# Experts written out in a row, and the turned products taken between the halves of a w2 chunk

**Profile.** The page is one execution under the profiler, slowest core; times in us unless marked ns, Lnnn a source line. Parts: engine busy times, 40 slices in busy tenths (PEclk is TensorE's granted clock), DMA queues, the critical chain, the costliest instruction groups (busy, mean ns, idle before and its releaser), DMA issues. The chain is left out here.

```text
span 2181.9 us, 26849 instructions
## 1 busy us (share of the span) xinstructions
PE 2034.2 (93%) x10598; PEld 1658.5 (76%) x10598; DVE 1395.2 (64%) x1327; ACT 1165.5 (53%) x1349; POOL 205.3 (9%) x225
## 2 busy tenths in 40 slices
PE   5999888998999999899887999999999999999994
PEld 3667568997888888787666877887788878788783
DVE  3642366346422333568665888888788978888884
ACT  4211265554322222543555676777677767778773
POOL 0101106411000000125210000000000000000001
PEclk9999999999999999999988999999999999999997
DMA  8676400021673423230235999999999999999993
GB/s 339 255 283 249 173 18 1 1 98 39 204 242 98 116 78 117 91 98 1 78 117 213 372 361 359 378 379 363 343 367 381 376 337 373 361 382 368 376 367 144
DMA packets 246644, 507.11 MB, mean 232 GB/s; under 512 B 12142, under 2 KB 81063, under 8 KB 240119
## 3 DMA queue, kind: packets, MB, share of 16 engines
q1 hardware_dynamic: 242816, 491.08, 62.3%
q0 software_dynamic: 3456, 14.16, 1.7%
q10 hardware_dynamic: 247, 0.09, 0.0%
HBM read 485.34 MB, written 19.96 MB: 232 GB/s over the span
## 5 line engine op out<-in xcount | busy, mean ns | idle before, releaser
L136 DVE TENSOR_TENSOR arena_r<-arena,arena_r 128x2048 fp32r<-128x2048 f32 (+1 forms) x432 | 917.2, 2135 | 362.2 <-ACT arena_r L132 361.1
L132 ACT ACTIVATE arena_r<-arena 128x2048 fp32r<-128x2048 f32 (+1 forms) x432 | 768.4, 1791 | 335.2 <-DMA arena<-in_moe_w 245.0
L2717 PE MATMUL bank<-arena_r,gate_rows_r 128*128 128x512 f32 x896 | 351.0, 392 | 0.0
L2715 PE MATMUL bank<-arena_r,arena_r 128*128 128x512 f32 x672 | 268.2, 399 | 2.0 <-DVE arena_r L136 2.0
L141 PE MATMUL bank<-hT_r,arena_r 128*128 128x512 f32 (+3 forms) x696 | 265.3, 381 | 4.0 <-DVE catT_r L136 4.0
L142 PE MATMUL bank<-catT_r,arena_r 128*128 128x512 f32 (+3 forms) x696 | 262.9, 378 | 0.0
L143 PE MATMUL bank<-hT_r,arena_r 128*128 128x512 f32 (+3 forms) x696 | 262.9, 378 | 0.0
L2716 PE MATMUL bank<-arena_r,arena_r 128*128 128x512 f32 x672 | 262.3, 390 | 0.0
L2717 PEld LDWEIGHTS bank<-arena_r,gate_rows_r 128*128 128x128 f32 x896 | 169.1, 189 | 36.5
L2746 PE MATMUL bank<-arena_r,hT_r 128*128 128x512 f32 x448 | 178.5, 398 | 15.8 <-DVE catT_r L2839 15.5
L2747 PE MATMUL bank<-arena_r,hT_r 128*128 128x512 f32 x448 | 175.2, 391 | 0.0
(11 more groups left out here) (417 smaller groups left out, 2831.4 us busy)
## 6 DMA issues: line engine op xcount, KB each, us to landing
arena<-in_moe_w SPq DMA_DIRECT2D x336, 1024.0 KB, 6.2
gate_rows<-in_ada_w SPq DMA_DIRECT2D x40, 1024.0 KB, 7.7
arena<-in_ffn_w SPq DMA_DIRECT2D x44, 512.0 KB, 5.1
arena<-in_ev_w_in SPq DMA_DIRECT2D x14, 1024.0 KB, 5.3
arena<-in_ffn_w SPq DMA_DIRECT2D x11, 1024.0 KB, 4.8
arena<-in_od_w_in SPq DMA_DIRECT2D x9, 1024.0 KB, 5.0
arena<-in_ada_w SPq DMA_DIRECT2D x8, 1024.0 KB, 14.4
expert_rows_in<-ada_bias_rows SPq DMA_DIRECT2D x8, 1024.0 KB, 7.2
```

The source lines that it names most:

```text
L132: return act.activation(rounded(hi), v, ACT.Copy)
L136: return dve.tensor_tensor(rounded(v), v, rounded(hi).bitcast(F32), ALU.subtract)
L2715: pe.matmul(out_bank, hi, wh[:, k, :], start=(kk == 0), stop=False)
L2717: mm = pe.matmul(out_bank, lo, wh[:, k, :], start=False, stop=(kk == KD - 1))
```

**Starting point.**

| what | value |
|---|---|
| time, median of three runs | 2178.29 us (2178.05 to 2183.41) |
| the profiled execution: its time, its span | 2183.86 us, 2181.9 us |
| TensorE matmul busy, of the span | 2034.2 us (93%) |
| VectorE busy | 1395.2 us (64%) |
| ScalarE busy | 1165.5 us (53%) |
| 1190 to 2155 us: TensorE, VectorE, ScalarE busy | 939.31, 817.21, 709.21 us of 965 |
| 1190 to 2155 us: moved by the transfers | 347.70 MB, 360 GB/s on the mean |

**Reference program.**

```python
def swiglu(h, w1, w3, w2):
    return (jax.nn.silu(h @ w1) * (h @ w3)) @ w2

def moe_swiglu(h, router, w1, w3, w2):
    logits = (h @ router).astype(F32)
    top_v, top_i = lax.top_k(logits, TOP_K)
    gates = jax.nn.softmax(top_v, axis=-1)
    weight = jnp.sum(jax.nn.one_hot(top_i, N_EXPERTS, dtype=F32) * gates[..., None], axis=-2).astype(h.dtype)
    out = jnp.zeros_like(h)
    for e in range(N_EXPERTS):
        out = out + weight[..., e:e + 1] * swiglu(h, w1[e], w3[e], w2[e])
    return out
```

**Change tried.** The experts are a plain row of eight, without a loop. On ScalarE and VectorE the split of w2's chunk moves from the end of its own turn into the start of the next one, and the turned product is taken between its two halves; for the last chunk the same is done behind the row. What is computed stays the same.

```diff
--- before.py
+++ after.py
@@ -2368,27 +2368,28 @@
 
         def at(e, times, add):
 
-            return times * e + add if isinstance(e, int) else 2 * times * e[0] + (times * e[1] + add)
+            return times * e + add
 
         def parity(e):
-            return (e if isinstance(e, int) else e[1]) % 2
+            return e % 2
+
+        def chunk_before(e, c):
+
+            return (e, c - 1) if c else (e - 1 if isinstance(e, int) else (e[0], e[1] - 1), NB - 1)
 
         def at_expert(v, e):
-            return v[:, bass.ds(at(e, 1, 0), 1)] if not isinstance(e, int) else v[:, e:e + 1]
+            return v[:, e:e + 1]
 
         def over_experts(eng, body):
 
-            body(0)
-            with eng.Fori(0, E // 2 - 1) as p:
-                body((p, 1))
-                body((p, 2))
-            body(E - 1)
+            for e in range(E):
+                body(e)
 
         def is_first(e):
-            return isinstance(e, int) and e == 0
+            return e == 0
 
         def is_last(e):
-            return isinstance(e, int) and e == E - 1
+            return e == E - 1
 
 
 
@@ -2423,18 +2424,18 @@
                     s = slot(kind, e, c, h)
                     if s != 2 * kind + h:
                         sp.wait_ge(s_used[0], 2 * NB * E - 1 + h)
-                    elif not (isinstance(e, int) and NB * e + c == 0):
+                    elif NB * e + c:
                         sp.wait_ge(s_used[kind], at(e, 2 * NB, 2 * c + h - 1))
                     sp.dma_start(half_view(RAW[s], kind), part).then_inc(s_w[s], 16)
 
-            def high_weights(act, kind, e, n):
-                for h in range(2):
+            def high_weights(act, kind, e, n, halves_of=(0, 1)):
+                for h in halves_of:
                     s = slot(kind, e, n, h)
                     act.wait_ge(s_w[s], at(e, 16 * NB, 16 * (n + 1)) if s == 2 * kind + h else 16 * NB * E + 16)
                     high(act, HIGH[s], RAW[s]).then_inc(s_hi[kind], 1)
 
-            def low_weights(dve, kind, e, n):
-                for h in range(2):
+            def low_weights(dve, kind, e, n, halves_of=(0, 1)):
+                for h in halves_of:
                     s = slot(kind, e, n, h)
                     dve.wait_ge(s_hi[kind], at(e, 2 * NB, 2 * n + h + 1))
                     low(dve, RAW[s], HIGH[s]).then_inc(s_lo[kind], 1)
@@ -2696,7 +2697,7 @@
                                 if not (first and c == 1):
                                     load(sp, 2, e, c - 1)
                             else:
-                                load(sp, 2, e - 1 if isinstance(e, int) else (e[0], e[1] - 1), NB - 1)
+                                load(sp, 2, e - 1, NB - 1)
                     over_experts(sp, body)
                     load(sp, 2, E - 1, NB - 1)
 
@@ -2780,7 +2781,7 @@
                 def _(act):
                     def turned_high(e, i, n):
                         act.wait_ge(s_ms, turns_before(e, i + 1))
-                        if not (isinstance(e, int) and NB * e + n < 2):
+                        if NB * e + n >= 2:
                             act.wait_ge(s_used[2], at(e, 2 * NB, 2 * n - 2))
                         act.activation(rounded(prodTh[:, (parity(e) + n) % 2, :]), bank[turn_bank(e, i)][:, :], ACT.Copy).then_inc(s_mh, 1)
 
@@ -2796,7 +2797,10 @@
                         i = 0
                         for c in range(NB):
                             if not (first and c == 0):
+                                eb, cb = chunk_before(e, c)
+                                high_weights(act, 2, eb, cb, (0,))
                                 turned_high(e, i, c - 1)
+                                high_weights(act, 2, eb, cb, (1,))
                                 i += 1
                             act.wait_ge(s_used[0], at(e, 2 * NB, 2 * c + 2))
                             if not (first and c < 2):
@@ -2810,10 +2814,11 @@
                             for g in gathers(c, last):
                                 gathered_high(act, e, i, g, 1 - parity(e), at(e, 2, 2 + g))
                                 i += 1
-                            high_weights(act, 2, e, c)
                     front_act(act)
                     over_experts(act, body)
+                    high_weights(act, 2, E - 1, NB - 1, (0,))
                     turned_high(E - 1, NB, NB - 1)
+                    high_weights(act, 2, E - 1, NB - 1, (1,))
                     copy_y(E)
 
                 @block.gpsimd
@@ -2843,7 +2848,10 @@
                         i = 0
                         for c in range(NB):
                             if not (first and c == 0):
+                                eb, cb = chunk_before(e, c)
+                                low_weights(dve, 2, eb, cb, (0,))
                                 turned_low(e, i, c - 1)
+                                low_weights(dve, 2, eb, cb, (1,))
                                 i += 1
                             more = not (last and c == NB - 1)
                             if more:
@@ -2857,10 +2865,11 @@
                             for g in gathers(c, last):
                                 gathered_low(dve, e, i, g, 1 - parity(e))
                                 i += 1
-                            low_weights(dve, 2, e, c)
                     front_dve(dve)
                     over_experts(dve, body)
+                    low_weights(dve, 2, E - 1, NB - 1, (0,))
                     turned_low(E - 1, NB, NB - 1)
+                    low_weights(dve, 2, E - 1, NB - 1, (1,))
 
         experts(0)
         full = nc.values_load(most[0:1, 0:1], engines=mybir.ALL_ENGINES, min_val=0, max_val=LAT)
```

**Estimate beforehand.** The prediction took TensorE as nearly the limit in the expert stage and summed 2178.3 - 7.5 (jump gaps) - 2.6 (slow matmuls) - 15.5 (turned products) + 5 (new weight waits) = 2157.7; it predicted 2158 us, range 2151 to 2169 us.

**After the run.** The kernel now needs 1.1% less time.

The kernel takes 2156.93 us (median of 4 runs, 2150.79 to 2159.86) where the kernel before takes 2178.47 us (median of 4). The ratio is 0.9892, with an interval of 0.9865 to 0.9919: faster by 1.1%.

The account below looks back on a forecast made before the run.

Parts of the forecast that it names:

- The limit: Expert stage: TensorE is nearly the limit, one chunk about 16.8 us, 56 of them some 943 us of the 965.
- The jumps back: Where the expert loop jumps back, on TensorE: 7.5 us of gaps and about 2.6 us of slow matmuls go.
- The late turned product: Expert stage, TensorE waiting for the turned products' subtraction, behind w2's second half: nearly all of 15.5 us should go.
- The give-back: Expert-stage weight transfers, asked for faster by a faster TensorE: new waits for weights may take 5 us.
- The way to the other side: VectorE, held at the transposes, falls behind with the next chunk's weights, transfers never catch up: 2186 us; slower given 0.03.

**Why the prediction was right.**

- **The limit.** The prediction said that in the expert stage TensorE is nearly the limit, with 16.8 us for a chunk. That held: with the waits gone the stage runs at 16.81 us from the transposes of one chunk to the next (17.27 us in the two chunks of an expert that also transpose the next expert's gathered rows), TensorE idle for 0.00 of 720 us between 1311 and 2031 us.
- **The main cause.** Two kinds of stops of TensorE went away, and both were shown alone. With the experts in a row but the old order the kernel took 2171.2 us against 2181.5, and the stage 11.4 us less. With the new order but the loop kept it took 2170.6 us, and the stage 21.2 us less. With both the stage takes 32.2 us less, 926.2 in place of 958.4 us. These are lengths in single profiled executions; a second one gave 956.6 us for the kernel before, so they are good to some 2 us.
- **The jumps back.** They were put at 7.5 us of gaps and 2.6 us of slow matmuls. Removing them alone shortened the stage by 11.4 us, and the loop put back into the kernel after lengthened it by 11.0 us (937.2 for 926.2). At the first jump 10.91 us pass from the last w2 matmul to the transposes behind 24 matmuls, where 25 steps of 0.227 us are 5.67: 5.2 us lost at one jump, of which the two listed gaps are 3.2. From 1534.10 to 1537.20 us, behind the 2.40 us gap, the granted clock is 0.50, the 1.2 GHz level, and the matmuls step by about 0.43 us; then it is 2.4 GHz again. In a second execution of the kernel before the listed gaps came to 3.8 us and not 7.5, so this term's price varies between executions. The Trainium skill (Advanced Engine Details and Errata, Control Flow Timing) puts a compare-and-branch at about 108 ns; the traces show far more at a jump back, and no run here tells what fills it.
- **The late turned product.** The prediction said that the turned product stood behind the split of w2's second half, hence behind its transfer, and that nearly all of 15.5 us would go. It went to 1.4 us: with the turned product between the two halves of w2 the subtraction of one chunk started 1.75 us behind its transposes, where it had started 6.2 us behind them. But 14.1 us of listed gaps were worth 21.2 us of the stage, so this term was too small. An idle time is counted from a matmul's modelled end, 0.39 us behind its start, and a matmul in the stream starts 0.227 us behind the one before; with the slower step behind the gap (0.34 us, 1193.93 to 1194.27) each stop costs 0.28 us more than its row says. That is about 4 us for 14 stops. The remaining 3 us are in the timeline of the kernel before too. Behind the longest stop, 1.95 us, eight matmuls step by 0.43 us, with the granted clock at 0.51 from 1335.86 to 1339.26 us, which costs 1.6 us; and five times the first w2 matmul comes 0.2 to 0.26 us late, with the slower step behind it, in rows that list no idle time at all (1702.61 us behind 1702.19, as one of them), 1.7 us together.
- **The give-back.** 5 us of new waits for weights were put in the sum. That step failed. None came: between 1200 and 2120 us TensorE waits for no weights, with the transfers at 380 GB/s on the mean from 1200 to 2100 us against 367 before. They had that much left: in the kernel before their queue waits 784 us of the 965 for matmuls to free a buffer (510.2 us for those of w1 and w3, 274.0 for those of w2), so that a share of 1.00 was TensorE's own pace and no full queue. The Trainium skill (DMA: Bandwidth & Descriptors, Where 436 GB/s comes from) sets about 358 GB/s for HBM, the chip's main memory, to one core. Here one core held 380 over 900 us, above that figure; the measurement decides, and the same page of the Trainium skill, in its section Measured, gives it as what each core gets when both of a pair stream.
- **Why the total was still right.** 2157.7 us was the sum and 2156.9 the measurement, but by errors against each other, and so in part by luck. The stage gained 32.2 us and not the 20.6 forecast for it: 5 us of give-back that did not come, about 6 us too little for the late turned product, and 1 us too little for the jumps. On the other side stands a later start that was no term of the sum: in the two profiled executions the stage starts at 1194.5 us in place of 1186.7, and what follows it takes 0.5 us longer, which leaves 23.9 us; on a second look at both it starts at 1194.2 in place of 1190.5, and 27.0 us are left. The medians of four runs lie 21.5 us apart. Part of the later start is spread between executions; the rest is unexplained.
- **The way to the other side.** VectorE held at the transposes was to fall behind with the next weights. It does not: with the change ScalarE waits 17.7 us for the transposes from 1190 to 2120 us, and TensorE waits for no weights behind it; with the turned product even ahead of both halves ScalarE waits 134.8 us, and the stage takes the same 926.3 us.

**What to carry to other kernels.**

When an engine's stream takes small, early-ready work behind a large piece that waits for a transfer, put the small piece ahead of it and use what the matmuls do first to cover the large one; putting it ahead of all of the large piece is no better, and leaves a bare wait where nothing covers it (4.9 us behind the last chunk here). To price the removal of a stop on TensorE, take the distance between the starts of the matmuls around it minus the normal step, not the idle time listed, and add the slower matmuls behind it. A transfer share of 1.00 is not a ceiling where every transfer waits for TensorE to free a buffer: look at what short stretches reach (up to 396 GB/s in 22.5 us of the kernel before) ahead of charging a give-back.

**What the hardware showed beyond that.**

A jump back of the loop can stop TensorE twice, once at the jump and once nine matmuls on: 2.40 and 0.82 us at 1534.10 and 1538.68 us, and at the second jump 1.25 and 3.01 us at 1778.19 and 1783.55 us. With the new order and the loop kept, the pairs are 1.96 and 1.89, then 1.89 and 1.05 us. It is not always so: in a second execution of the kernel before the first jump shows no stop at the jump itself and one of 2.05 us nine matmuls on, and the second jump 0.46 and 1.29 us. Entering the loop and leaving it show no issue wait at all in these three profiles.
